# A mixture-of-experts stage whose up products are computed from split rows and split weights

### What does this kernel compute?

```python
def expert_block(args):
    toks, e = args                      # 128 places of one expert
    xb = xf[toks]                       # 128 x 1024 rows
    return (jax.nn.silu(xb @ w1[e]) * (xb @ w3[e])) @ w2[e]   # w1, w3: 1024 x 256; w2: 256 x 1024

yb = lax.map(expert_block, (buf_tok.reshape(nb, EXPERT_BLOCK), blk_eid))
y = jnp.zeros((n, d), h.dtype).at[buf_tok].add(yb.reshape(p, d) * buf_gate[:, None])
```

### What does the change do?

The up product of a block becomes three fp32r products: high rows by high weights, high rows by low weights, low rows by high weights. ScalarE copies the turned rows twice, once as they are and once rounded to fp32r, and GpSimd subtracts to get the low part. ScalarE also copies the second half of the up product out of PSUM, GpSimd does the gating product, and ScalarE copies the whole output. VectorE only splits weights: each expert's 128 x 4096 raw tile into a high and a low one, two experts held at a time (`RAW = 2`), as soon as the up products of the expert two places earlier are through. The first two experts' up weights and the first four experts' down weights are loaded in the routing stage; there ScalarE and GpSimd split the first two.

```diff
-def dispatch(nc, c):
+def dispatch(nc, c, w13, w2):
...
+            for ex in range(RAW):
+                pool.wait_ge(high_done, ex + 1)
+                pool.tensor_tensor(c.wa_lo[:, ex, :, :], c.wa_raw[:, ex, :, :], c.wa_hi[:, ex, :, :].bitcast(F32), ALU.subtract).then_inc(low_done, 1)
...
+        @block.sync
+        def _(sp):
+            for ex in range(RAW):
+                sp.dma_start(c.wa_raw[:, ex, :, :], w13[ex]).then_inc(weights_in[ex], 16)
+            for ex in range(SLOTS):
+                sp.dma_start(c.wb[:, ex, :, :], w2[ex]).then_inc(down_in, 16)
+            sp.wait_ge(down_in, SLOTS * 16)
+
         @block.scalar
         def _(act):
+            for ex in range(RAW):
+                act.wait_ge(weights_in[ex], 16)
+                act.activation(c.wa_hi[:, ex, :, :], c.wa_raw[:, ex, :, :], ACT.Copy).then_inc(high_done, 1)
             act.wait_ge(step, 2)
             act.activation(eg[:, :, :], eg[:, :, :], ACT.Exp).then_inc(act_done, 1)
...
+            do(dve.tensor_scalar(ends[:, RAW:], blocks_f[:, 0:N_EXP - RAW], 2.0, None, ALU.add))
+            do(dve.tensor_copy(c.split_before[:, :], ends[:, :]))
...
     KE = DE // P
     with Phase(nc, "moe") as ph:
-        wa, wb = ph.sb("wa", [P, SLOTS, KD, 2 * DE]), ph.sb("wb", [P, SLOTS, KE, D])
+        wa_raw, wa_hi, wa_lo, wb = c.wa_raw, c.wa_hi, c.wa_lo, c.wb
         idx = ph.sb("idx", [P, SLOTS], I32)
-        xg, xT = ph.sb("xg", [P, SLOTS, D]), ph.sb("xT", [P, 2, D])
+        xg = ph.sb("xg", [P, SLOTS, D])
+        xT, xT_hi, xT_lo = ph.sb("xT", [P, D]), ph.sb("xT_hi", [P, 2, D], F32R), ph.sb("xT_lo", [P, 2, D], F32R)
+        plain = ph.sb("plain", [P, 2, DE])
         act1, prod, prodT = ph.sb("act1", [P, 2, DE]), ph.sb("prod", [P, 2, DE]), ph.sb("prodT", [P, 2, DE])
...
-            with sp.Fori(0, N_EXP // SLOTS) as i:
-                for p in range(SLOTS):
-                    ex = i * SLOTS + p
-
+            def load(ex, p, i):
+
+                sp.wait_ge(e["split"], ex + (1 - RAW))
+                wa_of = w13[ex] if isinstance(ex, int) else w13[bass.ds(ex, 1)].rearrange("a p k n -> p (a k) n")
+                sp.dma_start(wa_raw[:, p % RAW, :, :], wa_of).then_inc(wa_in[p % RAW], 16)
+                if i is not None:
                     done = sp.value_load(c.blocks_before[0:1, bass.ds(ex, 1)], min_val=2, max_val=NB + 2)
-
...
+                    sp.wait_ge(wb_in[p], i * 16)
                     sp.wait_ge(e["down"], done)
                     sp.dma_start(wb[:, p, :, :], w2[bass.ds(ex, 1)].rearrange("a p k n -> p (a k) n")).then_inc(wb_in[p], 16)
+
+
+            for ex in range(RAW, SLOTS):
+                load(ex, ex, None)
+            with sp.Fori(1, N_EXP // SLOTS) as i:
+                for p in range(SLOTS):
+                    load(i * SLOTS + p, p, i)
...
+            def low_x(t, p):
+                pool.wait_ge(e["x_high"], t + 2)
+                pool.tensor_tensor(xT_lo[:, p, :], xT[:, :], xT_hi[:, p, :].bitcast(F32), ALU.subtract).then_inc(e["x_low"], 1)
+
+            def multiply(t, p):
+                pool.wait_ge(e["silu"], t + 1)
+                pool.wait_ge(e["p_turned"], t + 1)
+                pool.tensor_tensor(prod[:, p, :], plain[:, p, :], act1[:, p, :], ALU.mult).then_inc(e["prod"], 1)
+
+            def both(t, n):
+                p = n % 2
+                multiply(t + 1, 1 - p)
+                low_x(t + 2, p)
+
+            pool.sem_inc(e["x_low"], 1)
+            pool.sem_inc(e["prod"], 2)
             last = last_step(pool)
-            pool.memset(none[:, :], 0.0).then_inc(none_ready, 1)
             for n in range(SLOTS):
                 gather(n, n)
+            low_x(0, 0)
+            multiply(0, 0)
+            low_x(1, 1)
+            pool.memset(none[:, :], 0.0).then_inc(none_ready, 1)
             with pool.Fori(1, NB // SLOTS) as i:
                 with pool.If(i < last + 1):
                     for n in range(SLOTS):
+                        both(i * SLOTS - (SLOTS - n), n)
                         gather(i * SLOTS + n, n)
+            both(last * SLOTS, 0)
+            both(last * SLOTS + 1, 1)
+            multiply(last * SLOTS + 3, 1)
 
...
             def slot_of(ex, arrived):
 
                 for n in range(SLOTS):
-                    pe.wait_ge(arrived[n], (ex + (SLOTS - n)) // SLOTS * 16 + 16)
+                    pe.wait_ge(arrived[n], (ex + (SLOTS - n)) // SLOTS * 16)
                 return ex % SLOTS
 
...
             def turn_x(t, n):
                 pe.wait_ge(x_in[n], t * (16 // SLOTS) + (16 - n * (16 // SLOTS)))
 
-                pe.wait_ge(e["xa"], t + 1)
-                pe.wait_ge(e["xv"], t + 1)
+                pe.wait_ge(e["x_high"], t + 1)
...
             def up(t, p):
                 ex = expert_of(t)
-                pe.wait_ge(e["xa"], t + 2)
-                pe.wait_ge(e["xv"], t + 2)
-                slot = slot_of(ex, wa_in)
+                pe.wait_ge(e["x_low"], t + 2)
+                pe.wait_ge(e["split"], ex + 1)
+                slot = ex % RAW
 
                 pe.wait_ge(e["prod"], t + 1)
-                for k in range(KD):
-                    last = pe.matmul(pu[:, p, :], xT[:, p, k * P:(k + 1) * P], wa[:, bass.ds(slot, 1), k, :].rearrange("p a n -> p (a n)"), start=(k == 0), stop=(k == KD - 1))
-                last.then_inc(e["up"], 1)
+                def weights(w, k):
+                    return w[:, bass.ds(slot, 1), k, :].rearrange("p a n -> p (a n)")
+
+                split_products(pe, pu[:, p, :], lambda k: xT_hi[:, p, k * P:(k + 1) * P], lambda k: xT_lo[:, p, k * P:(k + 1) * P],
+                               lambda k: weights(wa_hi, k), lambda k: weights(wa_lo, k), KD).then_inc(e["up"], 1)
...
             def copy_x(t, p):
                 act.wait_ge(e["x_turned"], t + (SLOTS + 1))
 
                 act.wait_ge(e["up"], t + 1)
-                act.activation(xT[:, p, 0:G], tx[:, 0, :], ACT.Copy).then_inc(e["xa"], 1)
+                act.wait_ge(e["x_low"], t + 1)
+                act.activation(xT[:, :], tx[:, :, :].rearrange("p b n -> p (b n)"), ACT.Copy).then_inc(e["xa"], 1)
+                act.activation(xT_hi[:, p, :], tx[:, :, :].rearrange("p b n -> p (b n)"), ACT.Copy).then_inc(e["x_high"], 1)
 
             def silu(t, p):
                 act.wait_ge(e["up"], t + 3)
                 act.wait_ge(e["prod"], t + 1)
-                act.activation(act1[:, p, :], pu[:, p, 0:DE], ACT.Silu).then_inc(e["silu"], 1)
+                act.activation(act1[:, p, :], pu[:, p, 0:DE], ACT.Silu)
+                act.activation(plain[:, p, :], pu[:, p, DE:], ACT.Copy).then_inc(e["silu"], 1)
...
             def copy_y(t, p):
                 act.wait_ge(e["down"], t + 3)
-                act.wait_ge(e["y_free"], t + 1)
-                act.activation(y[:, p, 0:G], py[:, 0, :], ACT.Copy).then_inc(e["ya"], 1)
+                act.wait_ge(y_out[p], t * 8 + (16 if p == 0 else 8))
+                act.activation(y[:, p, :], py[:, :, :].rearrange("p b n -> p (b n)"), ACT.Copy).then_inc(e["ya"], 1)
                 act.wait_ge(e["ya"], t + 2)
-                act.wait_ge(e["yv"], t + 2)
                 act.sem_inc(e["alone"], 1)
                 act.dma_start(y_dram[t], y[:, p, :]).then_inc(y_out[p], 16)
...
             def both(t, n):
                 p = n % 2
+                copy_prod(t, p)
                 silu(t + 1, 1 - p)
-                copy_prod(t, p)
                 copy_x(t + 2, p)
                 copy_y(t, p)
 
-            act.wait_ge(none_ready, 1)
             copy_x(0, 0)
             silu(0, 0)
             copy_x(1, 1)
+            act.wait_ge(none_ready, 1)
...
         @block.vector
         def _(dve):
-            dve.sem_inc(e["xv"], 1)
-            dve.sem_inc(e["yv"], 1)
-            dve.sem_inc(e["prod"], 2)
-            for p in range(2):
-                dve.sem_inc(y_out[p], 16)
-            last = last_step(dve)
-
-            def copy_x(t, p):
-                dve.wait_ge(e["x_turned"], t + (SLOTS + 1))
-                dve.wait_ge(e["up"], t + 1)
-                dve.tensor_copy(xT[:, p, G:], tx[:, 1, :]).then_inc(e["xv"], 1)
-
-            def multiply(t, p):
-                dve.wait_ge(e["silu"], t + 1)
-
-                dve.wait_ge(e["p_turned"], t + 1)
-                dve.tensor_tensor(prod[:, p, :], pu[:, p, DE:], act1[:, p, :], ALU.mult).then_inc(e["prod"], 1)
-
...
-            def both(t, n):
-                p = n % 2
-                multiply(t + 1, 1 - p)
...
+            dve.sem_inc(e["split"], RAW)
+            dve.sem_inc(e["high"], RAW)
+
+            def split(ex, p, arrived):
+                slot = p % RAW
+                dve.wait_ge(wa_in[slot], arrived)
+
+                done = dve.value_load(c.split_before[0:1, ex:ex + 1] if isinstance(ex, int) else c.split_before[0:1, bass.ds(ex, 1)],
+                                      min_val=2, max_val=NB + 2)
+                dve.wait_ge(e["up"], done)
```

(47 more changed lines are left out.)

### What did one profiled run look like?

How to read it: one execution, slowest core, us unless ns; L and a number is a source line. 1 busy time by engine, 2 the same in 40 slices (tenths; PEclk the granted TensorE clock), 3 DMA queues, 4 the chain that set the end, 5 groups by cost and what they waited for, 6 DMA issues and landing times. The chain is left out here.

```text
span 3592.9 us, 43145 instructions
## 1 busy us (share of the span) xinstructions
PE 3255.4 (91%) x15900; PEld 2526.3 (70%) x15901; DVE 1397.0 (39%) x1944; ACT 1087.2 (30%) x1743; POOL 625.9 (17%) x488
## 2 busy tenths in 40 slices
PE   5899999999699999998999998999898599999970
PEld 4677888888589999987888887877787344444430
DVE  6544385486434444433233232344322411111117
ACT  4455211111133333323444443337332011111113
POOL 3110111111322221211101100044321110010004
PEclk8999999999899999998999999999999699999995
DMA  2212211221223333214122211543332456896439
GB/s 112 91 54 70 71 59 59 75 71 49 86 87 81 88 95 80 81 53 179 62 80 74 80 59 72 195 146 119 113 123 94 187 195 243 315 347 235 160 122 374
DMA packets 164060, 443.15 MB, mean 123 GB/s; under 512 B 13360, under 2 KB 70720, under 8 KB 147936
## 3 DMA queue, kind: packets, MB, share of 16 engines
q1 hardware_dynamic: 137760, 345.90, 28.5%
q0 software_dynamic: 16928, 61.52, 4.6%
q10 hardware_dynamic: 9216, 33.56, 2.3%
HBM read 310.12 MB, written 130.81 MB: 123 GB/s over the span
## 5 line engine op out<-in xcount | busy, mean ns | idle before, releaser
L145 PE MATMUL front_pp<-h_hi,front_w_hi 128*128 128x512 f32 (+1 forms) x1152 | 455.9, 396 | 24.9 <-POOL h_lo L483 24.9
L146 PE MATMUL front_pp<-h_lo,front_w_hi 128*128 128x512 f32 (+1 forms) x1152 | 451.6, 392 | 0.0
L147 PE MATMUL front_pp<-h_hi,front_w_lo 128*128 128x512 f32 (+1 forms) x1152 | 451.4, 392 | 0.0
L2159 PE MATMUL moe_pu<-moe_wa,moe_xT 128*128 x832 | 368.6, 596 | 4.6 <-issue 2.9
L583 DVE SCALAR_TENSOR_TENSOR front_work<-front_work,front_taps 128x2048 f32<-128x2048 f32 x120 | 312.5, 2604 | 4.3
L2159 PEld LDWEIGHTS moe_pu<-moe_wa,moe_xT 128*128 128x128 f32 x832 | 158.9, 191 | 205.2 <-issue 205.2
L145 PEld LDWEIGHTS front_pp<-h_hi,front_w_hi 128*128 128x128 f32 (+1 forms) x1152 | 217.2, 189 | 74.7 <-POOL h_lo L483 19.3
L146 PEld LDWEIGHTS front_pp<-h_lo,front_w_hi 128*128 128x128 f32 (+1 forms) x1152 | 217.4, 189 | 48.3 <-issue 1.9
L147 PEld LDWEIGHTS front_pp<-h_hi,front_w_lo 128*128 128x128 f32 (+1 forms) x1152 | 217.1, 188 | 47.2
L487 POOL TENSOR_TENSOR front_w_lo<-front_raw,front_w_hi 128x1024 fp32r<-128x1024 f32 x37 | 110.9, 2998 | 700.9 <-ACT front_w_hi L379 700.9
L2178 PE MATMUL moe_py<-moe_wb,moe_prodT 128*128 x416 | 194.8, 611 | 37.8 <-issue 22.8
(11 more groups left out here) (349 smaller groups left out, 6198.7 us busy)
## 6 DMA issues: line engine op xcount, KB each, us to landing
moe_wa<-in_w_dram SPq DMA_DIRECT2D x32, 2048.0 KB, 10.9
moe_wb<-in_w_dram SPq DMA_DIRECT2D x32, 1024.0 KB, 6.9
y_blocks<-moe_y ACTq DMA_DIRECT2D x52, 512.0 KB, 6.0
mix_gate<-wide SPq DMA_DIRECT2D x48, 512.0 KB, 3.9
wide<-front_work SPq DMA_DIRECT2D x20, 1024.0 KB, 6.5
front_raw<-in_w_blocks_dram SPq DMA_DIRECT2D x37, 512.0 KB, 4.3
kept<-front_work SPq DMA_DIRECT2D x12, 1024.0 KB, 6.4
delta_qkv<-kept SPq DMA_DIRECT2D x48, 256.0 KB, 11.6
```

The lines of the kernel that those rows point to most:

```text
L145: eng.matmul(out, w_hi(k), x_hi(k), start=(k == 0), stop=False)
L146: eng.matmul(out, w_hi(k), x_lo(k), start=False, stop=False)
L147: last = eng.matmul(out, w_lo(k), x_hi(k), start=False, stop=(k == n - 1))
L2159: last = pe.matmul(pu[:, p, :], xT[:, p, k * P:(k + 1) * P], wa[:, bass.ds(slot, 1), k, :].rearrange("p a n -> p (a n)"), start=(k == 0), ...
```

### How fast was the old version?

| what | value |
| --- | --- |
| time, median of 3 runs | 3593.7 us (3593.42 to 3594.85) |
| the profiled execution: time and span | 3594.54 us, 3592.9 us |
| mean granted clock of TensorE, as a share of full speed | 0.957 |
| TensorE busy over the span | 3255.4 us, 91% |
| VectorE, ScalarE, GpSimd busy over the span | 39%, 30%, 17% |
| from 3000 to 3400 us, within the experts' blocks: TensorE busy | 95.7 to 95.9 us of each 100 |
| the same stretch: VectorE, ScalarE, GpSimd busy of each 100 us | 14.5 to 15.1, 14.8 to 15.6, 9.2 to 9.6 us |
| the same stretch: share of the DMA engines | 0.76, 0.92, 0.78, 0.51 of each 100 us |
| `moe_wa` (w1 and w3 of one expert, 2048 KB): 32 loads, median from issue to landing | 10.9 us |
| `moe_wb` (w2 of one expert, 1024 KB): 32 loads, median from issue to landing | 6.9 us |

### What did the forecast say?

The prediction took the way from turned rows to up product to replace TensorE as the block loop's limit: loop 625 us, 10 less; routing about 12 and first low part 4 more; sum +6 to +10, forecast 3601 us, range 3558 to 3650.

### Did it help?

Run time went up by 4.7%.

| | before | after |
| --- | --- | --- |
| time, median | 3594.3 us (4 runs, 3593.4 to 3598.3) | 3763.9 us (4 runs, 3763.2 to 3768.0) |
| span of the profiled execution | 3592.9 us | 3762.0 us |
| ratio after to before | | 1.0473 (95% interval 1.0456 to 1.0490) |

The change costs 170 us. The two traces say in which stage.

A forecast was written before the change was run, and what follows sets the result against it.

The forecast's parts named there:

- the direction: Sign of the whole kernel's change: chances 0.51 slower, 0.36 faster, 0.13 within 0.2%.
- Three fp32r products in place of one fp32 product: Up product on TensorE in the experts' block loop: 5.44 us instead of about 6.86, 1.4 us less a block.
- The way from the turned rows over two copies and a subtraction: Block loop, ScalarE's copies then GpSimd's subtraction before the next up product: a quiet block takes 11.5 us, against 12.22 before.
- A split beside the subtraction: Block loop, VectorE's split beside GpSimd's subtraction: adds 0.9 us, 12.4 us a block, in about 30 of 52 blocks.
- The length of the split: VectorE's two passes over 4096 elements in the block loop: some 9 to 10 us, at 1.27 ns an element.
- The routing: Ahead of the loop, Exp calls stand behind ScalarE's two weight copies and VectorE waits: about 12 us lost.
- the first block: Ahead of the block loop, making the first low part costs 4 us more.
- The way to the other side: Strongest faster case: the subtraction runs at 2.4 us beside the split, the routing loses 10 us, time 3570 us.

### Why was the prediction wrong?

The main cause of the measured 170 us is this: VectorE's split of an expert's weights (a cast and a subtraction over 128x4096) and GpSimd's subtraction that makes the low rows did not run at the same time: one stood until the other's instruction was through. The split was released at the moment at which the subtraction was due, so in 30 of 52 blocks the subtraction took 6.24 us instead of 2.34, and TensorE stood for 4.6 us instead of 0.7 before the up product. Holding the split back until that subtraction is done, with nothing else changed, took the time from 3763.9 to 3594.3 us.

The prediction, 3601 us with a range of 3558 to 3650, had the direction, at a chance of 0.51, and named the place at which the split and the subtraction meet, but took the meeting for a small slowdown and not for a standstill, and missed the size by 163 us. Point by point:

- Three fp32r products in place of one fp32 product were to save 1.4 us of TensorE a block. About right: 24 products at 0.233 us are 5.6 us against 6.86, so 1.3 us.
- The way from the turned rows over two copies and a subtraction was to become the limit, at 11.5 us for a block without a split beside it. Right in kind, 0.2 us short: with the split delayed a block took 11.74 us in mean against 12.17 before, and the loop became 18.5 us shorter than before the change.
- A split beside the subtraction was to add 0.9 us to a block, 12.4 us in all, in about 30 blocks. This step failed. The number of blocks was right (30). But such a block takes 17.06 us where they follow one another, 5.3 us above the quiet ones. The subtraction takes 6.24 us instead of 2.34, which is 3.9 us; the remaining 1.4 us are seven or so products after the wait at 0.43 instead of 0.23 us each, as TensorE, after it had stood for 4.6 us, came back at the lower of its two clock levels, 1.2 GHz (0.59 of full speed was granted over the 4 us around the end of such a wait). Over the loop, TensorE's wait for the subtraction grew from 42.4 us with the split delayed to 160.1 us, 117.7 us; the other 50.0 of the loop's 167.7 us, 1.7 us for each of the 30 blocks, I put down to the lower clock, of which 0.91 was granted in a stretch of 100 us against 1.00 with the split delayed. TensorE's busy time fits that: 3253.1 us in the changed kernel, 3203.3 us with the split delayed, 49.8 us more for the same 16316 products. The prediction had no term for the clock. This share is read from the traces alone: no run kept TensorE busy through the wait.
- For the 0.9 us the prediction gives no sum. The means that it names lie 0.6 us apart: 3.0 us for such a subtraction in the front stage, 2.4 us in a quieter one. A mean over 37 subtractions, some beside VectorE and some not, says how often they met there. What it costs when they meet every time is how long VectorE's instruction still runs. In the changed kernel a pass of 4.8 us that starts 0.8 us ahead holds the other up for 4 us. The length of the split was not what failed: it took 7.1 us (2.29 + 4.83), less than the 9 to 10 us forecast.
- The routing was to lose about 12 us, with VectorE waiting for ScalarE, and the first block 4 us. Near in size, 14.0 and 4.8 us, but the first of them partly by luck. Undoing the early loads and splits in the routing, with the split delayed, gave 14.2 us back: 3580.1 us, 0.36% under the kernel before. Of the cause only a part was seen: VectorE waited 6.6 us for ScalarE, about half of the forecast, and was held up for 10 us behind GpSimd's passes over weights, the same exclusion with the roles reversed; 2.8 us of waits that the kernel before had in this place fell away.

The trace of the kernel before already had the price, in single rows of its front stage (start us, us, engine, line, operation):

```profile
473.90 2.35 DVE L583 SCALAR_TENSOR_TENSOR front_work<-front_work,front_taps 128x2048 f32<-128x2048 f32 x1
473.99 4.52 POOL L487 TENSOR_TENSOR front_w_lo<-front_raw,front_w_hi 128x1024 fp32r<-128x1024 f32 x1 [18.99 <-ACT front_w_hi L379]
476.29 4.37 DVE L583 SCALAR_TENSOR_TENSOR front_work<-front_work,front_taps 128x2048 f32<-128x2048 f32 x1
```

GpSimd's subtraction started when VectorE's instruction had 2.26 us left and took 4.52 us, against 2.39 us with no VectorE instruction beside it. VectorE's next instruction then took 4.37 us instead of 2.35. Subtractions of the same stage that started with 1.62 and 0.97 us left took 3.87 and 3.22 us.

The way to the other side that the prediction named, 3570 us if the subtraction ran at 2.4 us beside the split, is near what the delayed split gave once they no longer met: 3594 us with the routing's loss, 3580 us without it. Beside an uncut pass of the split it never ran so; with VectorE's second pass cut in eight pieces it took 2.5 us beside it, and the kernel 3598.8 us.

The Trainium skill's page "SBUF — State Buffer", section "Who interferes with whom", states that VectorE and GpSimd share one pair of ports, that it is an exclusive lock held for a whole instruction, that VectorE takes it for an instruction with two inputs in SBUF against a GpSimd instruction that reads SBUF, or for copies and casts in a two-port mode, and that whichever issued first makes the other wait completely. By that rule the subtraction would have been priced at VectorE's remaining time, 4.05 us, plus its own 2.34, an estimate of 6.39 us. The traces agree: it took 6.25 us; 1.64 instead of 0.73 us for the GpSimd product behind a cast; and 8.44 us for a VectorE step of 16 columns behind a GpSimd pass.

### What carries over to other kernels?

Before giving VectorE and GpSimd work at the same time, lay their instructions on the time axis: where the short one sits on the way to the bound engine, price it at the whole remainder of the long one (here 4.05 us, of which 3.9 us showed), not at an average slowdown. Single rows of a trace show whether two kinds of instructions meet in this way; a mean hides it. The remedy need not remove work: holding the long pass back by one wait gave 169.6 us of 3764, and cutting it in eight pieces gave 165. And an early start in a stage that looks idle has to be checked against what the engines there still have to do in order: taking it out gave 14 us.

### What did the runs show of the hardware that was not expected?

- VectorE and GpSimd excluded each other by whole instructions in both directions: GpSimd's 2.34 us became 6.25 us behind a 4.83 us pass, and VectorE's 0.18 us became 8.44 us behind an 8.8 us pass. A wait was over at the next end of an instruction: with pieces of 0.68 us it was 0.2 us. VectorE's reduction and reciprocal in the routing, 0.22 and 0.25 us, kept their durations while GpSimd's passes were open.
- The exclusion showed as a longer duration, not as idle time with a releaser, so the view of waits names the engine that waits for the result and not the one that caused it. VectorE's pass itself took 4.83 us in the changed kernel and 4.42 us with the split delayed. The 0.41 us fit GpSimd's product, which had its turn between VectorE's two passes and ran on for 0.55 us after the start of the second; no run takes it alone.
- GpSimd's issue of a gather took 2.34 us beside VectorE's cast with the split delayed, in 30 of 52 blocks, against 1.00 us in mean in the changed kernel.
- The eight products of fp32 took 6.86 us for a block, three times eight products of fp32r 5.6 us, with 0.233 us between them at the full clock and 0.427 us at half of it.
